# The last three chunks of the gate projection move behind w_down, and the eight last loads get buffers of their own

**Profile.** The page is one execution under the profiler, slowest core; times in us unless marked ns, Lnnn a source line. Parts: engine busy times, 40 slices in busy tenths (PEclk is TensorE's granted clock), DMA queues, the critical chain, the costliest instruction groups (busy, mean ns, idle before and its releaser), DMA issues.

```text
span 892.0 us, 6315 instructions; the slowest of 8 cores (888.1 to 892.0 us)
## 1 busy us (share of the span) xinstructions
PE 654.9 (73%) x2737; PEld 242.8 (27%) x2737; DVE 214.6 (24%) x218; ACT 98.5 (11%) x151; POOL 29.7 (3%) x33
## 2 busy tenths in 40 slices
PE   1356559999999346789999797767767577666665
PEld 0022114434455112136322332221213222211111
DVE  0021004457767772346401200000002000000001
ACT  1452008001000101133100100010000010000000
POOL 3000001000700000000000000000000000000000
PEclk9787858999999759998777688998989998999998
DMA  8999999999999999999999999999999999999995
GB/s 278 330 343 337 338 338 339 331 336 344 343 327 339 346 331 329 329 335 331 340 333 351 344 345 345 342 345 343 348 343 335 334 337 343 341 344 339 338 345 188
DMA packets 37435, 297.64 MB, mean 334 GB/s; under 512 B 4076, under 2 KB 4760, under 8 KB 16416
## 3 DMA queue, kind: packets, MB, share of 16 engines
q1 hardware_dynamic: 36304, 296.27, 97.9%
q10 hardware_dynamic: 656, 0.95, 0.3%
q0 software_dynamic: 448, 0.03, 0.0%
HBM read 296.19 MB, written 0.52 MB: 333 GB/s over the span
## 4 chain that ended last, share of the span: by engine, by line
DMA 76%; PE 17%; SPq 3%; DVE 3%; issue 0%; ACT 0%; DVEq 0%; ACTq 0%
DMA stage<-in_w_ada 17%; PE PS L1089 13%; DMA wide<-in_w_ada 12%; DMA broad<-in_w_up 12%; DMA broad<-in_w_down 9%; DMA stage<-in_w_in 8%; DMA broad<-in_w_gate 7%; DMA stage<-in_w_down 7%; DMA broad<-in_w_out 3%; SPq L516 2%; PE PS L1291 1%; PE PS L1111 1%; DVE acc_first L840 1%; DVE acc L840 1%; PE PS L1189 1%; DVE acc_gate L840 1%
## 5 line engine op out<-in xcount | busy, mean ns | idle before, releaser
L1089 PE MATMUL PS<-broad,h 128*64 128x512 f32 (+1 forms) x768 | 183.2, 630 | 64.8 <-DMA broad<-in_w_up 40.6
L1152 PE MATMUL PS<-stage,xT 128*128 128x512 f32 x320 | 144.3, 611 | 1.7 <-ACT rawB L599 1.7
L1089 PEld LDWEIGHTS PS<-broad,h 128*64 128x64 f32 x768 | 57.3, 151 | 188.0 <-issue 99.7
L1152 PEld LDWEIGHTS PS<-stage,xT 128*128 128x128 f32 x320 | 62.1, 196 | 81.7 <-issue 77.6
L840 DVE SCALAR_TENSOR_TENSOR acc<-stage,sil,acc 128x2048 f32<-128x2048 f32 x30 | 70.5, 2350 | 38.5 <-DMA stage<-in_w_ada 36.1
L1111 PE MATMUL PS<-wide,silp 128*32 128x512 f32 x256 | 46.4, 863 | 42.8 <-DMA wide<-in_w_ada 42.0
L1089 PE MATMUL PS<-broad,hid 128*64 128x512 f32 x192 | 48.6, 653 | 24.2 <-DMA broad<-in_w_down 24.2
L1055 DVE COPY both<-PS 128x2048 f32<-128x2048 f32 (+1 forms) x2 | 3.2, 1624 | 242.9 <-PE PS L1089 242.9
L1089 PE MATMUL PS<-stage,own 128*64 128x384 f32 x128 | 28.9, 579 | 37.2 <-DMA stage<-in_w_in 37.1
L1089 PE MATMUL PS<-stage,hid 128*64 128x512 f32 x144 | 36.3, 629 | 17.4 <-DMA stage<-in_w_down 17.4
L1189 PE MATMUL PS<-stage,own 128*32 128x512 f32 (+1 forms) x256 | 34.8, 670 | 7.7 <-DMA stage<-in_w_in 7.7
(11 more groups left out here) (187 smaller groups left out, 372.3 us busy)
## 6 DMA issues: line engine op xcount, KB each, us to landing
stage<-in_w_ada SPq DMA_DIRECT2D x64, 1024.0 KB, 20.3
wide<-in_w_ada SPq DMA_DIRECT2D x16, 2048.0 KB, 30.2
broad<-in_w_gate SPq DMA_DIRECT2D x16, 2048.0 KB, 26.7
broad<-in_w_up SPq DMA_DIRECT2D x16, 2048.0 KB, 39.0
stage<-in_w_in SPq DMA_DIRECT2D x32, 768.0 KB, 26.3
broad<-in_w_down SPq DMA_DIRECT2D x12, 2048.0 KB, 27.2
stage<-in_w_down SPq DMA_DIRECT2D x18, 1024.0 KB, 13.4
broad<-in_w_out SPq DMA_DIRECT2D x8, 2048.0 KB, 25.6
```

The source lines that it names most:

```text
L1089: last = mm(PS[half_rows(h), bank + b, 0:n], x, w[:, c:c + n], start=start, stop=stop)
L1152: last = mm(PS[:, bank, :], xT[:, k, P * t:P * t + P], columns(k), start=(k == 0), stop=(k == KC - 1))
```

**Starting point.**

- time, median of 3 (lowest to highest): 892.95 us (891.62 to 893.47)
- the profiled execution: its own time, its span: 893.84 us, 892.0 us
- cores' spans: 888.1 to 892.0 us
- TensorE matmul, VectorE, ScalarE busy: 654.9, 214.6, 98.5 us
- DMA: moved, mean rate: 297.64 MB, 334 GB/s
- issue to landing, median: w_out, w_gate, w_up: 25.6, 26.7, 39.0 us
- issue to landing, median: w_down loads of 1 MB: 13.4 us
- share of DMA in the chain that ended last: 76%

**Computes.**

```python
mod = silu(c) @ w_ada + b_ada                # w_ada is 2048 x 12288: six blocks of 2048 columns
sh1, sc1, gt1, sh2, sc2, gt2 = split(mod, 6)
h = rms_norm(x, g_mix_pre) * (1 + sc1) + sh1
y = concat(attention A, attention B, conv C)(h @ w_in) @ w_out
x = x + gt1 * rms_norm(y, g_mix_post)
h2 = rms_norm(x, g_ffn_pre) * (1 + sc2) + sh2
f = (silu(h2 @ w_gate) * (h2 @ w_up)) @ w_down        # hidden width 5632
x = x + gt2 * rms_norm(f, g_ffn_post)
```

**Patch.** The last block gives up its last three chunks (`LATE`): VectorE accumulates 61 chunks instead of 64. The three chunks are loaded behind w_down as two units of 1 MB and two of 512 KB (one for each half of the columns). The row of the first 13 chunks is kept in `gate_part`, without the factor g_ffn_post, which now stands alone in `grow2`; TensorE puts `gate_part` into two free accumulator banks and adds the late chunks to it with silu(c) spread over 64 columns as the weights. The scaling by the reciprocal root and the gating are two operations, and the gating comes last. The eight last loads (four of w_down, four of w_ada) go to slots 0 to 7, which come free as the pairs of w_down are used.

```diff
+U_GATE = U_LAST + 4
+U_END = U_GATE + 4
+LATE = 3
+LATE_BANK = 0
-ADA_END = len(ADA_BLOCKS) * KC
+ADA_END = len(ADA_BLOCKS) * KC - LATE
-ADA_BEFORE = {..., U_Q: 10, U_Q + 1: 1, U_Q + 2: 1, U_Q + 4: 1}
+ADA_BEFORE = {..., U_Q: 10}
...
+        if item == ("w", U_LAST):                                   # rings()
+            ends = {v[0]: v[3] for v in lives}
+            for s in range(U_END - U_LAST):
+                over = ends[BROAD_LIVES[s // 2][0]]
+                lives.append([s, n - 1, place["w", U_END], over, max(used[last] for last in over)])
...
+                elif U_GATE <= u < U_GATE + 2:                      # SyncE
+                    load(to[:, :], v_ada[:, KC - LATE + u - U_GATE, 5 * D:6 * D])
+                elif u >= U_GATE + 2:
+                    src = v_ada[:, KC - 1, 5 * D:6 * D].rearrange("p (h b n) -> p h b n", h=2, b=2)[:, :, u - U_GATE - 2, :]
+                    load(to[:, 0:HALF].rearrange("p (h n) -> p h n", h=2), src)
...
-            ada_steps(2)                                            # VectorE, between the steps on the keys
...
-            ada_steps(1)
...
-            ada_steps(ADA_END - ADA_IN_ATT - taken[0])
...
-            for n, kept in enumerate((grow, grow2)):
+            for n, kept in enumerate((grow, gate_part)):
                 dve.wait_ge(g_row, n + 1)
                 nc.vector.tensor_copy(kept[:], two_banks(GATE_BANK[n])).then_inc(g_copied, 1)
...
+            nc.vector.tensor_copy(sil_wide[:], sil[:, KC - LATE:KC].unsqueeze(2).broadcast_to([P, LATE, OWN]))\
+                .then_inc(sil_spread, 1)
...
+            nc.vector.tensor_copy(grow2[:], two_banks(GATE_BANK[1])).then_inc(g_kept, 1)
...
+            link(nc.vector.tensor_scalar(yg[:], yg[:], tss[:, 2, 3:4], None, ALU.mult))
             for b in range(2):
                 f = slice(BANK * b, BANK * b + BANK)
-                nc.vector.scalar_tensor_tensor(x1[:, f], yg[:, f], tss[:, 2, 3:4], x1[:, f], ALU.mult, ALU.add)\
-                    .then_inc(o_made, 1)
+                dve.wait_ge(unit_used, U_GATE + 3 + b)
+                link(nc.vector.tensor_tensor(yg[:, f], PS[:, LATE_BANK + b, :], yg[:, f], ALU.mult))
+                nc.vector.tensor_tensor(x1[:, f], yg[:, f], x1[:, f], ALU.add).then_inc(o_made, 1)
...
+            for b in range(2):                                      # TensorE, ahead of the last w_down units
+                for h in range(2):
+                    mm(PS[half_rows(h), LATE_BANK + b, :], ident[:, OWN * h:OWN * h + OWN], gate_part[:, BANK * b:BANK * b + BANK],
+                       start=True, stop=False)
...
-            pe.wait_ge(f_sq, 2)
-            add_up(2)
+            for u in range(U_GATE, U_GATE + 2):
+                halves(LATE_BANK, sil_wide[:, u - U_GATE, :], arrived(u), D, False, False).then_inc(unit_used, 1)
+                if u == U_GATE:
+                    pe.wait_ge(f_sq, 2)
+                    add_up(2)
+            for b in range(2):
+                w = arrived(U_GATE + 2 + b)
+                for h in range(2):
+                    last = mm(PS[half_rows(h), LATE_BANK + b, :], sil_wide[:, LATE - 1, :], w[:, BANK * h:BANK * h + BANK],
+                              start=False, stop=True)
+                last.then_inc(unit_used, 1)
```

More of the change, by code:

```diff
@@ L53 @@
 U_LAST = U_ONE + DOWN - 2 * PAIRS - 2
-U_END = U_LAST + 4
+U_GATE = U_LAST + 4
+U_END = U_GATE + 4
+LATE = 3
 EDGE_TILE = 2
@@ L67 @@
 F_BANK = 2
+LATE_BANK = 0
 ADA_BLOCKS = (3, 4, 2, 5)
-ADA_END = len(ADA_BLOCKS) * KC
+ADA_END = len(ADA_BLOCKS) * KC - LATE
 KV_LOADS = KC // 2
-ADA_BEFORE = {U_KV + 1: 2, U_KV + 2: 3, U_KV + 3: 4, U_A: 5, U_A + 1: 9, U_A + 2: 10, U_A + 3: 10, U_Q: 10,
-              U_Q + 1: 1, U_Q + 2: 1, U_Q + 4: 1}
+ADA_BEFORE = {U_KV + 1: 2, U_KV + 2: 3, U_KV + 3: 4, U_A: 5, U_A + 1: 9, U_A + 2: 10, U_A + 3: 10, U_Q: 10}
 ADA_BEFORE.update({U_C + 7 + n: 1 for n in range(8)})
@@ L113 @@
 UNIT_TAKES = ([1.7] * KC + [6.4] * 4 + [8.7, 10.1, 10.1, 8.4] + [0.6] * KC + [0.7] * 7 + [2.0] * 8 + [0.7] +
-              [2.2] * 2 + [1.3] * (KC // 2 - 2) + [1.2] * (2 * KC) + [0.9] * KC + [1.2] * PAIRS + [0.6] * (U_LAST - U_ONE) + [0.4] * 4)
-ADA_TAKES, KEYS_TAKE = 0.8, 5
+              [2.2] * 2 + [1.3] * (KC // 2 - 2) + [1.2] * (2 * KC) + [0.9] * KC + [1.2] * PAIRS + [0.6] * (U_LAST - U_ONE) + [0.4] * 4 + [0.6] * 2 + [0.4] * 2)
+ADA_TAKES = 0.8
 def no_load(item):
@@ L137, in load_size @@
     if u >= U_O:
-        return 0.5 if u >= U_LAST else 1.0 if u >= U_ONE else 1.5 if GATE_AT[1] <= u < U_D else 2.0
+        return 0.5 if u >= U_LAST and u not in (U_GATE, U_GATE + 1) else 1.0 if u >= U_ONE else 1.5 if GATE_AT[1] <= u < U_D else 2.0
     return QC / D if U_Q <= u < U_O else 1.0
@@ L152, in expected @@
         for (kind, n), landed in waiting:
-            after = n - 1 if kind == "w" else {0: U_KV - 1, ADA_AT_KEYS: U_Q - 1}.get(n, -1)
+            after = n - 1 if kind == "w" else {0: U_KV - 1}.get(n, -1)
             if kind == "a" and n >= ADA_END - ADA_IN_ATT:
@@ L158, in expected @@
                 continue
-            start = max(used[kind, n - 1], used["w", after] + (KEYS_TAKE if kind == "a" and n == ADA_AT_KEYS else 0), landed)
+            start = max(used[kind, n - 1], used["w", after], landed)
             used[kind, n] = start + (ADA_TAKES if kind == "a" else UNIT_TAKES[n])
@@ L301, in hybrid_block @@
         grow2 = sb("grow2", [P, HALF], R_X + 24576)
+        gate_part = sb("gate_part", [P, HALF], R_OWN)
+        sil_wide = sb("sil_wide", [P, LATE, OWN], R_RAWB + 8192)
         h2 = sb("h2", [P, KC, OWN], R_T + 24576)
@@ L426, in hybrid_block @@
         g_kept = sem("g_kept")
+        sil_spread = sem("sil_spread")
         y_sq = sem("y_sq")
@@ L907, in _ @@
                                     ALU.add).then_inc(mod_add, 1)
-            ada_steps(ADA_AT_KEYS - ADA_AT_COLS)
+            ada_steps(ADA_AT_KEYS - taken[0])
             dve.wait_ge(table_in, 16 * N_TABLE)
@@ L1008, in two_banks @@
                 return psf[:, BANK * n:BANK * n + 2 * BANK]
-            for n, kept in enumerate((grow, grow2)):
+            for n, kept in enumerate((grow, gate_part)):
                 dve.wait_ge(g_row, n + 1)
                 nc.vector.tensor_copy(kept[:], two_banks(GATE_BANK[n])).then_inc(g_copied, 1)
[L1013 to L1016, removed]
+            nc.vector.tensor_copy(sil_wide[:], sil[:, KC - LATE:KC].unsqueeze(2).broadcast_to([P, LATE, OWN]))\
+                .then_inc(sil_spread, 1)
+            dve.wait_ge(p_row, 1)
+            dve.wait_ge(g_copied, 1)
+            nc.vector.tensor_tensor(grow[:], two_banks(GATE_BANK[0]), grow[:], ALU.mult).then_inc(g_kept, 1)
+            dve.wait_ge(p_row, 2)
+            nc.vector.tensor_copy(grow2[:], two_banks(GATE_BANK[1])).then_inc(g_kept, 1)
             def rsqrt_rows(use, n):
@@ L1384, in _ @@
                 halves(F_BANK, hid[:, k, :], arrived(u), D, False, False).then_inc(unit_used, 1)
-            for u in range(U_LAST, U_END):
+            pe.wait_ge(g_copied, 2)
+            pe.wait_ge(sil_spread, 1)
+            for b in range(2):
+                for h in range(2):
+                    mm(PS[half_rows(h), LATE_BANK + b, :], ident[:, OWN * h:OWN * h + OWN], gate_part[:, BANK * b:BANK * b + BANK],
+                       start=True, stop=False)
+            for u in range(U_LAST, U_GATE):
                 b, k = divmod(u - U_LAST, 2)
```

**Estimate beforehand.** The prediction took the stream of weight loads (DMA busy 0.99 to 1.00) to bound the kernel. It summed 892.95 - 2.5 (shorter tail) + 0.4 (slower half loads) = 890.9 us, range 888.4 to 893.4 us.

**Effect.** The edit hardly moved the run time (+0.25%).

The changed kernel takes 895.48 us (median of 19 runs, 891.65 to 898.74) against 892.95 us of the kernel before: a ratio of 1.0025, 95% interval 1.0017 to 1.0034. It is slower by 2.5 us where 2.1 us faster was forecast. Two later comparisons of the same two kernels gave 1.0027 (1.0011 to 1.0043) and 1.0014 (1.0001 to 1.0028). (The ratios are those on record; the quotient of two medians differs from them by up to 0.0006.) The profiled execution of after took 894.20 us, with a span of 892.1 us on its slowest core, core 7.

What follows compares the result with a forecast made beforehand.

Steps and rivals of the forecast that it cites:

- a tail behind the last load shorter by 2.5 us: Kernel's end: 5.07 us before from the last half unit's matmuls to the last addition, 2.5 us after; saves 2.5 us.
- a stream of loads longer by 0.4 us: End of the weight stream: two more half loads, 1 MB, cost 3.46 less 3.04, about 0.4 us.
- The buffers of their own: Last eight loads: own slots bring little, as five slots already kept the queues full (DMA share 0.99).
- The tail's best case: Behind the last landing: one half's matmuls (1.08 us), a product (0.69 us) and an addition (0.7 us), 2.5 us.
- the reason given: End of the stream: half loads run at 280 to 323 GB/s, where 1 MB loads before them ran near 345.
- The strongest way that I had named to the slower side: Attention: units come 9 us earlier, TensorE saturated, queues run dry; half lost gives about 895.5 us; slower by over 0.2%: 0.13.
- the 9 us forecast: Kernel's end: the w_down sum is complete some 9 us before the stream ends (3 MB at 341 GB/s).

**Why the prediction was wrong.**

The forecast was 890.9 us: a tail behind the last load shorter by 2.5 us, a stream of loads longer by 0.4 us, nothing else. Measured were 895.48 us, 0.25% more than before. ("Tail" is the time from the landing of the last load of weights to the issue of the second store.)

**The main cause.** The gain at the end was mostly not there, and the way to it cost more than it brought. Behind the last landing the forecast left the matmuls of one half unit, a product and an addition, with TensorE's matmuls at the full clock. Over three profiles of the changed kernel, 24 cores, the tail was 4.7 us on average, against 5.2 us before: a gain of 0.5 us in place of 2.5. In 14 of those 24 cores the granted clock fell to 1.2 GHz at 874 to 881 us, ahead of the last landing. Their tails were 5.7 us on average, and 3.3 us in the other ten. Ahead of the fall TensorE had mostly only the 1.1 us of one half unit of w_down to do and then sat idle for about 2 us until the first late chunk landed. A late chunk then took up to 3.7 us at 1.2 GHz, arriving every 3 us, so TensorE fell behind the stream, and in the worst core the tail was 7.5 us. With four useless matmuls in that pause the clock fell to 1.2 GHz in none of eight cores, where it had fallen in six of eight without them. The mean tail went from 4.85 to 3.79 us and the time from 894.37 to 893.26 us, a gain of 1.0 us (standard error 0.5); in both of these kernels the first 1 MB loads of w_down are also issued one unit earlier than in the changed one. The Trainium skill, "TensorE: Matmul & The Clock Gate", section "HAM oscillation — how this bites in real kernels", describes this pattern: a burst of matmuls shorter than the wait for the next load, and the following burst at the low clock. The traces here agree, with 1.08 us of matmuls, 2.17 us of waiting, and 3.68 us in place of 1.94 for what follows. They also show nearly the same pauses in cores whose clock did not fall (1.1 us of matmuls, then 2.40 us idle, in one of them), so the pattern made a fall likely, and not certain.

**The buffers of their own, which I had priced at nothing.** The step was that five slots keep the queues full, so that giving the eight last loads slots of their own brings little. It does not just bring little, it costs: added alone to the kernel before, such slots for its four last loads made it 0.13% slower (1.0013, 1.0004 to 1.0021), and with them taken back the changed kernel stood at 1.0001 of before, 1.5 us (standard error 0.6) below the changed one on the same chip. With all eight loads issued ahead, the last half unit of w_down landed about 3 us behind the one before it though it is only 0.5 MB, just where the pause and the clock's fall follow, and the last two half units landed 1.3 us apart, less than the 1.4 us that VectorE takes for each. Round the five slots they landed up to 2.9 us apart, the clock fell ahead of the last landing in 4 of 16 cores, and the mean tail was 3.0 us. So what the clock cost and what the buffers cost overlap, and the two sums must not be added; no run has both the five slots and the added matmuls. Why the buffers cost 1.2 us where nothing else was changed and the tail stayed as it was is open.

**The tail's best case was 3.1 us, not 2.5.** I counted VectorE's product and addition once. Both halves queue for it (four operations of 0.69 us), which the timeline of a core without a fall of the clock shows: 2.74 us from the first product's start to the last addition's end. Only one core in 24 had 2.6 us, where the last two half units landed 1.9 us apart.

**The stream grew by 1.2 us and not by 0.4** (mean of the last landings 882.67 against 881.49 us, one profile each), and not for the reason given: in the last eight full slices of 1.8 us the loads of the changed kernel ran at a mean of 336 GB/s, against 280 to 323 at the end before. What took longer came behind those slices. In the last 4 us ahead of the last landing the 16 DMA engines were busy 0.50 of the time before and 0.25 after, on average over the cores (0.32 and 0.22 in the two other profiles of the change); in the slowest core of after it was 0.11, at 40 GB/s. The mean idle time of an engine there rose by 1.0 us, which is most of the 1.2 us if one takes it that evenly loaded engines would have ended together (an estimate from these shares). The Trainium skill, "DMA: Bandwidth & Descriptors", section "Why a DMA increments its semaphore by 16 and not by 1", says that a transfer runs on up to 16 engines that finish independently, and has landed only when every one has done its part; the falling share, with loads still landing, agrees. Why the engines end less evenly in the changed kernel is open. A second idle time rose as well, at 800 to 840 us, where 2 MB loads give way to 1 MB loads, from 0.2 to 0.9 to 1.2 us per core. There the fifth small load waits for TensorE's last pair, and in 10 of 24 cores after, none of 8 before, it was issued 5.3 to 5.8 us behind that pair's landing and not 3.7 to 4.9. That this is the change's doing is not shown: the kernel before with only the buffers added, which is unchanged in that passage, had 0.7 us. Issuing these loads one unit earlier left 0.7 us idle and gained 1.0 us with a standard error of 0.7.

**I summed for one core and the slowest of eight decides.** Two chips ran both kernels with the spans of all cores. On one the cores' mean span rose by 0.5 us (889.32 to 889.82) and the slowest stood 3.5 us above the mean in place of 2.7; on the other the mean rose by 1.2 us (890.86 to 892.11) and the slowest stood 2.9 us above it in place of 2.0. A tail of 2.6 to 7.5 us depending on the core's clock, where it had been 5.1 to 5.4 us in all of them, may be part of that. And the time above the slowest core's span was 2.13 to 2.16 us in every kernel with the late part against 1.79 to 1.82 us in every one without: 0.3 us, which I did not foresee and whose origin is open. Set against the forecast, the missing microseconds are thus about 2.0 in the tail, 0.8 in the stream, 0.8 in the distance of the slowest core and 0.3 outside the spans, 3.9 together; the first comparison missed the forecast by 4.6 us. As the profiles are single runs on different chips, this is an estimate of the shares.

**What held.** The strongest way that I had named to the slower side, a stream running dry in the attention because the units come 9 us earlier, did not happen: with the three chunks left out altogether and nothing put at the end, the kernel took 10.6 us less (0.9883, 0.9868 to 0.9898), as much as 3 MB cost or more. I had given that way 895.5 us, and 895.48 us were measured; that is chance, as the loss lies elsewhere. And the sum of w_down was complete 6.4 to 7.6 us ahead of the last landing, somewhat less than the 9 us forecast, but ahead enough that its squares and root were off the path.

**What to carry to other kernels.**

Work moved behind the last load of a DMA-bound stream must be priced at the clock that TensorE will have there, which depends on what it does in the microseconds before: thin bursts between loads ended at 1.2 GHz in 14 of 24 cores, and 1.9 us of added matmuls gained 1.0 us (standard error 0.5). Issuing the last loads far ahead is not free even when buffers are: it changes when they land relative to each other, and the engine behind them may want them spaced. A mean rate over the end of a stream does not tell when its last load lands; look at the DMA share of the last few microseconds. For a kernel whose time is that of the slowest of eight cores, read the tail in every core, since a shorter mean tail with a wider spread may gain nothing.

**What the runs showed of the hardware.**

- In 13 of 14 cores the granted clock fell to 1.2 GHz where TensorE had had just 1.1 to 1.3 us of matmuls between two pauses, the second of 1.5 to 2.5 us. Six of the ten cores whose clock stayed up had the same, with a second pause of 1.4 to 2.4 us.
- Besides 1.00 and 0.50 the records show long stretches at 0.81 in some cores, the same group of matmuls taking 2.28 us and not 1.94.
- The same kernel before took 892.95, 893.73, 894.53 and 907.55 us on four occasions, the last three on different chips.
- With several loads queued, two that are issued together can land in nearly any spacing: a load of 0.5 MB landed between 1.2 and 3.7 us behind the one before it, while the last eight loads together, 5.2 MB, came at 304 to 353 GB/s in 24 cores.
- The 16 DMA engines of a core do not end together: in the last 4 us ahead of the last landing they were busy 0.50 of the time on average before, and 0.22 to 0.32 in three profiles of the changed kernel.
